# Meta rows turned behind the first input product; last embedding tile centred by VectorE

### What does this kernel compute?

```python
def _layernorm(x, g, b):
    xf = x.astype(jnp.float32)
    mu = jnp.mean(xf, axis=-1, keepdims=True)
    var = jnp.mean(jnp.square(xf - mu), axis=-1, keepdims=True)
    y = (xf - mu) * lax.rsqrt(var + LN_EPS)
    return (y * g.astype(jnp.float32) + b.astype(jnp.float32)).astype(x.dtype)

# first_block; x is 1 x 512 x 1024, meta_tokens 16 x 1024
h = _layernorm(jnp.concatenate([meta, x], axis=1), ln_emb_g, ln_emb_b)
...
z = jnp.einsum('bld,dc->blc', h, w_in)        # w_in is 1024 x 1472
q_a, kv_a, k_pe, q_g, k_g, v_g = jnp.split(z, IN_OFFSETS, axis=-1)
...
```

### What was edited?

TensorE no longer turns the meta rows first: it turns the four token tiles, runs the first product block, and then turns the meta rows into a bank that is already free. Within the first block each of the eight steps waits for its own feature copy alone, in place of one wait for all. The wait for the meta columns moves ahead of the third block, and the wait for the remaining constant matrices behind the seventh. On VectorE the meta columns are scaled after the four feature copies, and the last token tile is centred by VectorE itself, in place of ScalarE.

```diff
-    "ln_out": [("ln0_out", 5)] + ...
+    "ln_out": [("ln0_out", 4)] + ...
@@ TensorE
             eng.wait_ge(*past("ident_in", 16))
-            eng.wait_ge(*past("ln0_out", 1))
-            b = next_bank()
-            free[b] = past("hT_dve", 1)
-            for k in range(KD):
-                ins = eng.transpose(PS[:, b, k * META:(k + 1) * META], HN[0:META, 4, k * P:(k + 1) * P],
-                                    ident[0:META, 0:META])
-            ins.then_inc(put("hT_psum", b), 1)
             column = []
             for t in range(NT):
-                eng.wait_ge(*past("ln0_out", t + 2))
+                eng.wait_ge(*(past("ln0_out", t + 2) if t < NT - 1 else past("ln0_last", 1)))
                 for k in range(KD):
                     if t == 0:
                         column.append(next_bank())
                         eng.wait_ge(*free[column[k]])
-                        free[column[k]] = past("hT_dve", k // 2 + 2) if k % 2 else past("hT_act", k // 2 + 1)
+                        free[column[k]] = past(("hT_act", "hT_dve")[k % 2], k // 2 + 1)
...
-            eng.wait_ge(*past("mats_in", 16))
-            eng.wait_ge(*past("hT_act", 4))
-            eng.wait_ge(*past("hT_dve", 5))
-
+            def turned_feature(k):
+                eng.wait_ge(*past(("hT_act", "hT_dve")[k % 2], k // 2 + 1))
+
+            def turn_meta():
+                eng.wait_ge(*past("ln0_out", 1))
+                b = next_bank()
+                eng.wait_ge(*free[b])
+                free[b] = past("hT_dve", 5)
+                for k in range(KD):
+                    ins = eng.transpose(PS[:, b, k * META:(k + 1) * META], HN[0:META, 4, k * P:(k + 1) * P],
+                                        ident[0:META, 0:META])
+                ins.then_inc(put("hT_psum", b), 1)
...
                 for k in range(KD):
+                    if n == 0:
+                        turned_feature(k)
                     ins = mm(PS[0:w, b, 0:b_ - a], w_in_s[:, k, c:c + w], HT[:, k, a:b_], k == 0, k == KD - 1)
...
             for n in range(7):
                 z_block(n)
+                if n == 0:
+                    turn_meta()
+                if n == 1:
+                    eng.wait_ge(*past("hT_dve", 5))
+            eng.wait_ge(*past("mats_in", 16))
@@ ScalarE
-            centre(4)
             eng.wait_ge(*past("embed_in", 16))
             for k in range(0, KD, 2):
-                eng.wait_ge(*past("hT_psum", k + 2))
-                A_(HT[:, k, 0:S], bank_of("hT_psum", k + 2), ACT.Identity, scale=embc[:, k:k + 1],
+                eng.wait_ge(*past("hT_psum", k + 1))
+                A_(HT[:, k, 0:S], bank_of("hT_psum", k + 1), ACT.Identity, scale=embc[:, k:k + 1],
                    bias=embc[:, KD + k:KD + k + 1]).then_inc(signal("hT_act"), 1)
...
-            eng.wait_ge(*past("ln0_out", 5))
@@ VectorE, centring(n)
                 eng.wait_ge(*latest("dve_step"))
+                if n == 4:
+                    ts(HN[:, t, :], HN[:, t, :], mv[:, t, 0:1], rst[:, t:t + 1], ALU.subtract, ALU.mult).then_inc(
+                        signal("ln0_last"), 1)
+                    return
                 stt(small[0:rows, 24 + t:25 + t], mv[0:rows, t, 0:1], -1.0, rst[0:rows, t:t + 1], ALU.mult,
                     ALU.mult).then_inc(signal("ln0_scale"), 1)
@@ VectorE, feature copies
             eng.wait_ge(*past("embed_in", 16))
-            eng.wait_ge(*past("hT_psum", 1))
-            tt(HT[:, :, S:L], bank_of("hT_psum", 1)[:, 0:KD * META].rearrange("p (k s) -> p k s", k=KD),
+            for k in range(1, KD, 2):
+                eng.wait_ge(*past("hT_psum", k + 1))
+                ts(HT[:, k, 0:S], bank_of("hT_psum", k + 1), embc[:, k:k + 1], embc[:, KD + k:KD + k + 1], ALU.mult,
+                   ALU.add).then_inc(signal("hT_dve"), 1)
+            eng.wait_ge(*past("hT_psum", 9))
+            tt(HT[:, :, S:L], bank_of("hT_psum", 9)[:, 0:KD * META].rearrange("p (k s) -> p k s", k=KD),
                across(embc[:, 0:KD]), ALU.mult).then_inc(signal("dve_step"), 1)
             eng.wait_ge(*latest("dve_step"))
             tt(HT[:, :, S:L], HT[:, :, S:L], across(embc[:, KD:2 * KD]), ALU.add).then_inc(signal("hT_dve"), 1)
-            for k in range(1, KD, 2):
-                eng.wait_ge(*past("hT_psum", k + 2))
-                ts(HT[:, k, 0:S], bank_of("hT_psum", k + 2), embc[:, k:k + 1], embc[:, KD + k:KD + k + 1], ALU.mult,
-                   ALU.add).then_inc(signal("hT_dve"), 1)
```

More of the change, by code:

```diff
@@ L81 @@
     "ln_std": [("ln0_std", 5)] + [(f"ln{n}_std", 4) for n in range(1, 5)],
-    "ln_out": [("ln0_out", 5)] + [(f"ln{n}_out", 4) for n in (1, 2, 3)] + [("ln4_out", 8)],
+    "ln_out": [("ln0_out", 4)] + [(f"ln{n}_out", 4) for n in (1, 2, 3)] + [("ln4_out", 8)],
     "ln_gb": [(f"ln{n}_gb", 32) for n in range(5)],
```

### What does the profiler show before the change?

One profiled execution on the slowest core, in us unless ns is written; L12 is line 12 of the kernel. 1 busy time (PEld: TensorE's weight loads), 2 busy tenths in 40 slices (PEclk: granted clock), 3 DMA queues, 4 the chain that ended last, 5 costly groups with the idle time before them and its releaser, 6 DMA issues.

```text
span 2320.4 us, 29252 instructions
## 1 busy us (share of the span) xinstructions
PE 2225.7 (96%) x10472; PEld 1818.6 (78%) x10472; DVE 1661.1 (72%) x1598; ACT 1221.1 (53%) x1226; POOL 338.9 (15%) x278
## 2 busy tenths in 40 slices
PE   7999959999999999999999999949999999999998
PEld 4668847888888888888888888838777778888886
DVE  3647678999999999999999999853466636433434
ACT  2135336777777767777777777633435532321320
POOL 5042011112111211111112112110130010000000
PEclk9999969999999999999999999979999999999999
DMA  7020149999999999999999999682221223223221
GB/s 275 1 87 19 49 154 355 398 396 381 382 393 379 389 379 379 396 378 375 397 375 388 388 378 391 244 280 83 86 86 37 109 91 128 74 108 109 75 107 37
DMA packets 141812, 552.99 MB, mean 238 GB/s; under 512 B 11585, under 2 KB 12737, under 8 KB 124657
## 3 DMA queue, kind: packets, MB, share of 16 engines
q1 hardware_dynamic: 128240, 507.29, 56.7%
q0 software_dynamic: 11024, 39.98, 6.8%
q10 hardware_dynamic: 2480, 4.80, 0.6%
HBM read 523.71 MB, written 26.21 MB: 237 GB/s over the span
## 4 chain that ended last, share of the span: by engine, by line
PE 76%; DVE 5%; DMA 2%; ACT 1%; issue 1%; POOL 0%; SPq 0%; DVEq 0%; ACTq 0%; POOLq 0%
PE PS L375 73%; PE PS L684 1%; PE PS L678 1%; DVE low L1887 1%; DMA ring<-w_gate_up 1%; ACT act L1589 1%; DVE small L2217 1%; DVE act L1706 0%; DVE ring_parts L2145 0%; DVE st L1679 0%; DVE act L1711 0%; PE PS L880 0%; PE PS L794 0%; DMA acc_d<-act,to_c 0%; DVE act L2244 0%
## 5 line engine op out<-in xcount | busy, mean ns | idle before, releaser
L375 PE MATMUL PS<-act_parts 128*128 128x512 f32 x3388 | 1066.9, 394 | 16.2 <-DVE act_parts L2037 7.7
L1887 DVE TENSOR_TENSOR low<-ring,act_parts 128x2048 fp32r<-128x2048 f32 x396 | 886.7, 2292 | 37.6 <-ACT act_parts L1384 37.4
L375 PEld LDWEIGHTS PS<-act_parts 128*128 128x128 f32 x3388 | 636.9, 189 | 147.9 <-issue 15.9
L1384 ACT ACTIVATE act_parts<-ring 128x2048 fp32r<-128x2048 f32 x396 | 729.7, 1914 | 10.8 <-PE PS L375 5.7
L375 PE MATMUL PS<-low,act_parts 128*128 128x512 f32 x1584 | 618.2, 390 | 0.0
L375 PE MATMUL PS<-act_parts,ring_parts 128*128 128x512 f32 (+1 forms) x1344 | 397.3, 383 | 0.0
L375 PEld LDWEIGHTS PS<-low,act_parts 128*128 128x128 f32 x1584 | 298.2, 188 | 60.4
L375 PEld LDWEIGHTS PS<-act_parts,ring_parts 128*128 128x128 f32 x1344 | 248.1, 188 | 59.0 <-issue 10.7
L375 PE MATMUL PS<-ring_parts,act_parts 128*128 128x512 f32 x1088 | 260.6, 391 | 3.1 <-DVE act_parts L2294 2.1
L375 PE MATMUL PS<-ring_parts 128*128 128x512 f32 (+1 forms) x672 | 255.6, 380 | 0.0
L2138 DVE TENSOR_TENSOR ring_parts<-ring,ring_parts 128x4096 fp32r<-128x4096 f32 x25 | 110.6, 4426 | 188.7 <-ACT ring_parts L1489 188.5
(11 more groups left out here) (249 smaller groups left out, 1648.5 us busy)
## 6 DMA issues: line engine op xcount, KB each, us to landing
ring<-w_gate_up SPq DMA_DIRECT2D x264, 1024.0 KB, 8.6
ring<-w_down SPq DMA_DIRECT2D x132, 1024.0 KB, 7.9
ring<-w_ff SPq DMA_DIRECT2D x16, 2048.0 KB, 7.6
ring<-w_in SPq DMA_DIRECT2D x12, 2048.0 KB, 10.6
ring<-w_o SPq DMA_DIRECT2D x1, 4096.0 KB, 24.6
ring<-w_out SPq DMA_DIRECT2D x2, 2048.0 KB, 8.3
acc_d<-ring POOLq DMA_DIRECT2D x5, 512.0 KB, 3.3
act<-x SPq DMA_DIRECT2D x4, 512.0 KB, 5.4
```

The lines of the kernel that those rows point to most:

```text
L375: return eng.matmul(o, lhsT, rhs, start=first, stop=last, **kw)
L1384: A_(W1hi[c % CS], W1[c], ACT.Copy).then_inc(sem["high"], 1)
L1887: tt(W1lo[c], W1[c], W1hi[c % CS].bitcast(F32), ALU.subtract).then_inc(sem["low"], 1)
```

### How fast was the old version?

| what | value |
|---|---|
| time, median of 3 runs (lowest to highest) | 2322.03 us (2321.7 to 2327.2) |
| the profiled execution: time, span | 2322.25 us, 2320.4 us |
| mean granted TensorE clock | 0.981 |
| TensorE busy | 2225.7 us (96%) |
| VectorE busy | 1661.1 us (72%) |
| ScalarE busy | 1221.1 us (53%) |
| chain that ended last: TensorE, VectorE, DMA | 76%, 5%, 2% |
| first part of `w_in` (1792 KB): issued at, time to landing | 3.10 us, 10.9 us |

### What did the forecast say?

TensorE was taken to pace the start: 3.5 us of earlier start plus about 1.9 us of clock, against 0.6 to 1.0 us of meta turns, gave 2.7 to 4.6 us gained; forecast 2317.8 us, range 2314 to 2321.5.

### What happened to the run time?

| | before | after |
|---|---|---|
| median (lowest to highest), us | 2322.29 (2321.31 to 2327.2) | 2317.65 (2316.69 to 2318.82) |
| span of the profiled execution, us | 2320.4 | 2315.8 |
| first product block starts, us | 20.56 | 15.70 |
| first sum-of-squares product ("the mark") starts, us | 64.38 | 58.62 |

The account below looks back on a forecast made before the run.

Parts of the forecast that it names:

- The first product starts earlier by about 3.5 us: Kernel start: 32 tile turns run without a stop, so the first product starts near 17.0 us, not 20.56; 3.5 us gained.
- If the gap disappears, the clock stays at 1.00: 1.9 us more: First product block: without the idle time ahead, TensorE's clock stays at 1.00, not 0.54, gaining about 1.9 us more.
- Eight meta turns between products cost 0.6 to 1.0 us: First products: the eight meta turns now stand between products and take 0.6 to 1.0 us off the gain.
- The fall of the clock in small waits between the first products: First products: the clock falls in small waits; with an expert-weight wait absorbing the shift, 2323 us is left.
- VectorE's centring comes earlier than TensorE needs it: Last token tile: centring on VectorE beside ScalarE's pair, 2.37 us for two, is done before TensorE needs the tile.
- The start's gain moves on: After the start: TensorE is busy 99.44 of 99.50 us to 120 us, and the expert loop should carry the gain.
- the 4.6 forecast: Kernel start: the summed gain with the full clock, 4.6 us, against 2.7 us with the slow clock.
- a wait for weights: Downstream of the start: an expert-weight wait absorbs the shift; with the clock falling in small waits, 2323 us is left.

### Why was the prediction right, and which step of it missed?

**The main cause.** TensorE's idle time between the turning of the token tiles and the first product fell from 2.52 us to 0.26, because each step of the first block waits for its own feature copy; and with the idle time went the slow products behind it, 1.70 us. Together that is 3.96 of the 5.76 us by which the first sum-of-squares product (the first product behind the first eight input blocks) starts earlier. It comes from a part of the change that the title doesn't name. Waiting for all eight copies again, with everything else of the change kept, brought back 2.52 us of idle time, a granted clock of 0.56 and a first block of 8.90 us in place of 7.20, and the first sum-of-squares product started at 63.77 us in place of 58.62 (64.38 before the change). That kernel took 0.9991 of the time before (0.9981 to 1.0), the changed one 0.9976 (0.9965 to 0.9987).

**"The first product starts earlier by about 3.5 us": right in kind, too small.** It starts 4.86 us earlier (20.56 to 15.70): 2.26 by the shorter wait, 1.33 by the stop for the meta rows' bank that is gone, and the rest by turns that ran faster (5.24 us for all 32, from a start 0.27 us later, where it had been 6.76 without the stop). The prediction let all 32 turns run at 0.2 to 0.25 us each, to 17.0; in the profiled execution they ended at 15.45, as TensorE's full clock came behind the start of the 14th turn, at 12.93 us, and halved the time between turns from 0.21 to 0.11 us. That part isn't secured by the change: the kernel that waits for all copies, with the same instructions up to there, reached the full clock at 15.87 and needed 6.44 us for its turns. With turns that slow the changed kernel's first product would start near 16.9 (an estimate: 15.70 plus the 1.20 us between 5.24 and 6.44), close to what was forecast.

**"If the gap disappears, the clock stays at 1.00: 1.9 us more": right, 1.70.** The granted clock of the first block was 1.00, and 0.54 before. The 1.9 set 8.7 us for the first block against the 6.8 us from one block's copy to the next; from its first product to its copy a block at full clock takes 7.20 us, and the slow one took 8.90. That the idle time is the cause is shown by filling it: with the wait for all eight copies and 20 useless turns inside it, the first product started at 18.25 us, when the copies were done, but its block took 7.20 us and not 8.90. The fall of the clock in small waits between the first products, which the prediction named as the way to a worse time, did not come: TensorE was busy for all of the 7.04 us from 15.70 to 22.74, at 1.00.

**"Eight meta turns between products cost 0.6 to 1.0 us": right, 0.80.** With the meta rows turned in front again, the stretch from the first product to the first sum-of-squares product was 42.12 us; in the changed kernel it is 42.92. What the move buys is the stop for the meta rows' PSUM bank, 1.33 us before the change and 1.98 with the meta rows in front of the otherwise changed kernel. Set against the 0.80, the stop before the change leaves about 0.5 us for the move itself. With the meta rows in front the first sum-of-squares product came 2.32 us later, in part because the turns of that run were slow.

**"VectorE's centring comes earlier than TensorE needs it": right.** VectorE ended the last tile at 13.30 us, and the first turn that reads it started at 14.30. With ScalarE centring it again, the tile was ready at 14.26 us and TensorE didn't wait, as its turns ran slowly in that run. With the changed kernel's faster turns ScalarE's tile would come about 0.3 us late (an estimate: its pair of tiles takes 2.37 us and would start at 12.19, so it ends near 14.56); no run shows that case.

**"The start's gain moves on": half right, and this is the step that missed.** The gain at the first sum-of-squares product is 4.86 + 1.70 − 0.80 = 5.76 us, above the 4.6 forecast. All of it arrives at the routing stage, at 313.37 us and not 319.13. Then 1.88 us are lost on the first expert products, some regained and some lost again, and the profiled spans end 4.6 us apart. The expert loop, where the prediction feared a wait for weights, lost nothing: it took 1145.78 us and not 1147.16. So the forecast of 2317.8 us, against 2317.65 measured, owes part of its closeness to luck: in the profiled executions two errors offset each other, as the start gained more than forecast and less than all of it was carried.

**Is the later loss a price of the change?** What took the 1.88 us is shown: TensorE's clock. In the changed kernel it rose from half to full at 344.02 us, 4.04 us behind the first of the stretch's products of 128x512 (339.98), and these ran at a mean granted clock of 0.52; in the kernel before it had risen 0.63 us ahead of them (344.97 and 345.60). Whether the change is to blame for the late rise isn't settled. In the kernel with the meta rows in front the clock was late too, by 3.52 us, and the stretch lasted 33.86 us against 34.09. In the other three profiled kernels it rose 0.65 to 1.13 us ahead of these products, and the stretch lasted 32.22 to 32.30 us, as before the change (32.21), though one of them, with ScalarE centring the last tile, began these products at 340.04, nearly when the changed kernel did. From the routing stage to the end the two kernels that arrived last took 2001.2 and 2001.3 us, the four that arrived earlier 2002.4 to 2005.0, and among these four an earlier arrival didn't go with a longer rest. With one profile of each kernel that is a spread and no cause. The interval of the ratio, 0.13% to 0.35% or 3.0 to 8.1 us, holds the 5.76 us of the start as well as the 4.6 of the spans.

### What carries over to other kernels?

Where a product waits for several copies, let each step wait for its own copy: the start moves up, and an idle time that lowers TensorE's clock for the first products may vanish with it; read both from the windows around the first product. When a small side tile stops the main tiles' turns through a shared PSUM bank, and the first block doesn't need it, turn it behind that block; here that was worth about 0.5 us. A gain at the start of a kernel of several stages is to be followed by landmarks, stage by stage, since a later stage's spread can come near to the gain: 3.8 us here, beside 5.76.

### What did the runs show of the hardware?

The turns ran at two speeds while the granted clock in the windows read 1.00 throughout. Of the same 32 turns, the line of the changed kernel and then that of the kernel that waits for all copies (minimum, median, maximum duration in ns):

```profile
L396 PE MATMUL PS<-cm,act x32: 272/273/444, 10.2 to 15.2; 128*128 128x128 f32 x32
```

```profile
L396 PE MATMUL PS<-cm,act x32: 273/421/445, 10.2 to 16.4; 128*128 128x128 f32 x32
```

Both speeds occur in each of the six profiles, and the trace's own records of the clock say where one gives way to the other. The first such record in each trace is a rise to 1.00, and the first quick weight load of a turn (about 0.14 us, where the slow ones take 0.23) follows within 0.1 us:

| kernel | first turn of a token tile, us | first record, a rise to 1.00, us | first quick weight load, us |
|---|---|---|---|
| changed | 10.2 | 12.93 | 12.97 |
| wait for all copies, filled with 20 turns | 10.2 | 13.94 | 14.03 |
| ScalarE centres the last tile | 9.9 | 15.13 | 15.21 |
| wait for all copies | 10.2 | 15.87 | 15.93 |
| before | 9.9 | 17.29 | 17.32 |
| meta rows first | 10.0 | 17.95 | 17.99 |

So the slow turns are turns at the lower clock, and TensorE had done nothing but turns before the clock rose. Ahead of the first record the column has nothing to go by and reads 1.00: there the durations tell the clock, and the column doesn't. The later the rise, the longer the turns took: in the four kernels that turn the tiles without a stop, 5.24, 5.49, 6.22 and 6.44 us, in the order of the table. The rise was latest in the two kernels whose turns are stopped for the meta rows' bank; whether the stop has a part in that isn't shown, as the four kernels without it differ by 2.9 us among themselves. The Trainium skill, in "TensorE: Matmul & The Clock Gate", Part 1, says that the array's clock is throttled by default, that activity releases it, and that the point of release varies between runs because the window in which activity is watched doesn't start with the kernel; the trace agrees on a first rise behind the first turns, at another moment in each profile. The Trainium skill, in "TensorE: Matmul & The Clock Gate", in its caveats on the clock's trace events (section "Seeing it yourself"), warns that these events have been seen to be unreliable; here the first record and the durations agree to 0.1 us in all six traces.

VectorE centred the 128x1024 tile from SBUF in 0.81 us, where ScalarE takes 1.24, while its 128x512 copies from PSUM take 0.80 each: twice the elements in about the same time. The Trainium skill's "VectorE: DVE Perf Modes", section "The perf-mode tier table", lists a doubled rate for this operation on 32-bit data in SBUF and says, in the section "Why PSUM operands drop a tier", that an operand in PSUM takes it away for such data; the trace agrees.
